# GpSimd computes the low half of every third weight unit in the mixers of the second block

## The edit

In the mixers of the second block the low half of units 6, 9, 12, ..., 54 (17 of the 56) is computed by GpSimd instead of VectorE, with the same operation on the same operands. GpSimd executes in order, and its new work stands between its old: units 6 to 15 ahead of `ret_rstd`, 18 to 39 ahead of the 16 tiles `after`, 42, 45 and 48 behind them, 51 and 54 behind the powers for the norm of the ssd branch.

```diff
+        def by_pool(pos):
+
+            block, l, u = next((b, l, pos - first_unit[b, l, "m"]) for b, l, name in reversed(stages)
+                               if name == "m" and (pos >= first_unit[b, l, "m"] or (b, l) == (0, 0)))
+            return block == 1 and 6 <= u < 57 and u % 3 == 0
+
...
+            def split(pos):
+
+                slot, n = unit_count(pos)
+                pool.wait_ge(hi_split[slot], n)
+                at, _ = raw_count(pos)
+                n = width(pos)
+                nc.gpsimd.tensor_tensor(w_lo[:, at, 0:n], raw[:, at, 0:n], w_hi[:, slot, 0:n].bitcast(F32),
+                                        ALU.subtract).then_inc(unit_split[slot], 1)
+
+            def splits(l, u0, u1):
+
+                for pos in range(first_unit[1, l, "m"] + u0, first_unit[1, l, "m"] + u1):
+                    if by_pool(pos):
+                        split(pos)
+
...
                         if block and name == "m":
+                            splits(l, 6, 18)
                             pool.wait_ge(ret_var_ready, l + 1)
                             nc.gpsimd.tensor_tensor(ret_rstd, ret_var, minus_half[:, :], ALU.pow) \
                                 .then_inc(ret_rstd_ready, 1)
+                            splits(l, 18, 42)
                             pool.wait_ge(da_ready, l + 1)
                             slot, n = used_count(first_unit[1, l, "m"] + 39)
                             pool.wait_ge(unit_used[slot], n)
...
                                     .then_inc(after_ready, 1)
+                            splits(l, 42, 51)
                             pool.wait_ge(mean_ready, mean_count(1, l, "s"))
                             nc.gpsimd.tensor_tensor(rp[:, :], ms[:, 2:4], minus_half[:, 0:2], ALU.pow) \
                                 .then_inc(rs_ready, 1)
+                            splits(l, 51, 57)
...
             def split(pos):
 
-                if pos >= last_unit:
+                if pos >= last_unit or by_pool(pos):
                     return
```

## The computation

```python
def second_block(x, ...):
    ...
    for l in range(DEPTH):                      # DEPTH = 2
        x = x + 0.5 * rmsnorm(swiglu_2(rmsnorm(x, ffn1_pre_g[l]), ...), ffn1_post_g[l])
        h = rmsnorm(x, mix_pre_g[l])
        (z, xbc, dt_raw, rq, rk, rv, rg, aq, ak, av, gate) = jnp.split(h @ w_in[l], offsets, axis=-1)
        y_ssd = ssd_mixer(z, xbc, dt_raw, conv_w[l], conv_b[l], ...)
        y_ret = retention_mixer(rq, rk, rv, rg, ret_gn_g[l], cos, sin)
        y_att = swa_sink_attention(aq, ak, av, attn_sinks[l], band_bias, band_mask)
        ys = jnp.stack([y_ssd, y_ret, y_att], axis=2)
        branch = jnp.einsum('blmc,mcd->blmd', ys, w_branch[l])
        gates = jax.nn.sigmoid((gate + b_gate[l]).reshape(bsz, L, N_BRANCH, D_MODEL))
        y = jnp.sum(gates * branch, axis=2) @ w_out[l]
        x = x + rmsnorm(y, mix_post_g[l])
        x = x + 0.5 * rmsnorm(swiglu_2(rmsnorm(x, ffn2_pre_g[l]), ...), ffn2_post_g[l])
    return x
```

## Where the time went without the edit

| quantity | value |
|---|---|
| median of 3 runs | 2566.43 us |
| profiled execution, its own time | 2563.43 us |
| its span | 2561.6 us |
| TensorE matmul (PE) busy | 2529.7 us, 99% |
| VectorE (DVE) busy | 1490.2 us, 58% |
| ScalarE (ACT) busy | 1246.1 us, 49% |
| GpSimd (POOL) busy | 81.7 us, 3% |
| low halves on DVE, line 1600 | 418 of them, 952.0 us in all, 2282 ns each |
| chain that ended last | PE 95%, DVE 4%, ACT 1% |

### Profiler output for the unedited kernel

How to read it: one execution, slowest core, us unless ns; L and a number is a source line. 1 busy time by engine, 2 the same in 40 slices (tenths; PEclk the granted TensorE clock), 3 DMA queues, 4 the chain that set the end, 5 groups by cost and what they waited for, 6 DMA issues and landing times.

```text
span 2561.6 us, 30041 instructions
## 1 busy us (share of the span) xinstructions
PE 2529.7 (99%) x12182; PEld 2109.2 (82%) x12182; DVE 1490.2 (58%) x1647; ACT 1246.1 (49%) x1632; POOL 81.7 (3%) x103
## 2 busy tenths in 40 slices
PE   7999999999999999999999999999999999999999
PEld 6888888888888888788888888888888888888887
DVE  5445664554456654654657586654644566576654
ACT  5445554454455544544555555544544556554543
POOL 0000000000000000000000020000000000020000
PEclk9999999999999999999999999999999999999999
DMA  7775455555654555566544543565656544534553
GB/s 229 210 244 178 148 181 181 191 184 184 222 181 139 178 193 182 196 220 204 185 159 146 172 147 132 184 192 180 192 190 204 190 148 148 173 132 149 190 191 120
DMA packets 309849, 459.09 MB, mean 179 GB/s; under 512 B 18208, under 2 KB 207952, under 8 KB 309456
## 3 DMA queue, kind: packets, MB, share of 16 engines
q1 hardware_dynamic: 306960, 452.90, 54.2%
q10 hardware_dynamic: 2752, 4.26, 0.7%
HBM read 452.91 MB, written 4.19 MB: 178 GB/s over the span
## 4 chain that ended last, share of the span: by engine, by line
PE 95%; DVE 4%; ACT 1%; issue 1%; DMA 0%; DVEq 0%; ACTq 0%; POOL 0%
PE acc L635 49%; PE work L635 37%; PE work L642 3%; DVE field L2081 1%; PE acc L874 1%; DVE w_lo L1600 1%; PE work L841 1%; PE work L859 1%; PE work L670 0%; DVE xt_lo L1624 0%; DVE h L1665 0%; PE work L1113 0%; PE acc L1129 0%; PE acc L1127 0%; PE work L1114 0%
## 5 line engine op out<-in xcount | busy, mean ns | idle before, releaser
L1600 DVE TENSOR_TENSOR w_lo<-raw,w_hi 128x2048 fp32r<-128x2048 f32 x418 | 952.0, 2282 | 640.8 <-ACT w_hi L1179 640.5
L1179 ACT CAST w_hi<-raw 128x2048 fp32r<-128x2048 f32 x418 | 793.8, 1904 | 385.0 <-PE work L635 172.9
L635 PE MATMUL work<-w_hi,xt_hi 128*128 128x512 f32 x1408 | 558.2, 396 | 10.2 <-DVE w_lo L1600 5.4
L635 PE MATMUL work<-w_hi,xt_lo 128*128 128x512 f32 x1408 | 549.9, 391 | 0.0
L635 PE MATMUL work<-w_lo,xt_hi 128*128 128x512 f32 x1408 | 549.1, 390 | 0.0
L635 PE MATMUL acc<-w_hi,yt_hi 128*128 128x512 f32 x1088 | 428.1, 393 | 0.0
L635 PE MATMUL acc<-w_hi,yt_lo 128*128 128x512 f32 x1088 | 424.1, 390 | 0.0
L635 PE MATMUL acc<-w_lo,yt_hi 128*128 128x512 f32 x1088 | 423.5, 389 | 0.0
L635 PE MATMUL acc<-w_hi,xt_hi 128*128 128x512 f32 (+2 forms) x864 | 337.4, 391 | 7.8 <-DVE field L1845 6.3
L635 PE MATMUL acc<-w_hi,xt_lo 128*128 128x512 f32 (+2 forms) x864 | 331.0, 383 | 0.0
L635 PE MATMUL acc<-w_lo,xt_hi 128*128 128x512 f32 (+2 forms) x864 | 330.8, 383 | 0.0
(11 more groups left out here) (159 smaller groups left out, 1636.4 us busy)
## 6 DMA issues: line engine op xcount, KB each, us to landing
raw<-ffn_w_dram SPq DMA_DIRECT2D x264, 512.0 KB, 4.4
raw<-w_in_dram SPq DMA_DIRECT2D x208, 512.0 KB, 4.5
raw<-w_ffn_in_dram SPq DMA_DIRECT2D x176, 512.0 KB, 4.7
raw<-w_ffn_out_dram SPq DMA_DIRECT2D x88, 512.0 KB, 4.4
raw<-w_branch_dram SPq DMA_DIRECT2D x48, 512.0 KB, 4.1
raw<-w_out_dram SPq DMA_DIRECT2D x32, 512.0 KB, 4.2
bias<-b_gate_dram SPq DMA_DIRECT2D x10, 512.0 KB, 6.8
raw<-w_branch_pool_dram SPq DMA_DIRECT2D x8, 512.0 KB, 4.0
```

Of the source, the lines that this page charges most:

```text
L635: last = nc.tensor.matmul(out, x[:, kt, k], y, start=start and n == 0, stop=stop and n == 2)
L1179: nc.scalar.copy(w_hi[:, slot, 0:n], raw[:, at, 0:n]).then_inc(hi_split[slot], 1)
L1600: nc.vector.tensor_tensor(w_lo[:, at, 0:n], raw[:, at, 0:n], w_hi[:, slot, 0:n].bitcast(F32), ALU.subtract).then_inc(unit_split[slot], 1)
```

## Forecast, written ahead of the run

TensorE was taken to bound the kernel, busy for 2529.7 of 2561.6 us. Unit 42 was to add about 4.5 us a layer, 9 us in all, the other sixteen units nothing: 2575.5 us, range 2568.5 to 2585 us.

## Timing with the edit

Slower: a run takes 0.86% more time than it did.

The kernel became slower: 2587.99 us against 2566.09 us (medians of four runs each), a ratio of 1.0086 with a 95% interval of 1.0074 to 1.0098. That is 21.9 us. The profiled execution after took 2588.61 us, its span 2586.8 us. The two profiled executions lie 25.2 us apart, more than the medians, mostly because the one before (2563.43 us) is 2.7 us under its median.

A forecast was written before the change was run, and what follows sets the result against it.

The forecast's parts named there:

- A lighter VectorE: Second block's mixers: 17 low halves fewer free some 39 us a layer on VectorE, at most 3.2 us on the path.
- Unit 42: Low half on GpSimd behind `after`: TensorE resumes 2 to 6 us later, about 4.5 us a layer, 9 us in all.
- The estimate of 3 to 6 us for GpSimd's subtraction: One low half of 2048 columns on GpSimd takes 3 to 6 us, scaled from the fastest `after` of 256 columns.
- The other sixteen units have two to three units of slack: Moved units except 42: each has two to three units of slack of some 6 us each, so no wait is expected.

## Review

### Why the prediction was right about slower and wrong about how much

**The main cause.** The change made the kernel 21.9 us slower because three of the 17 low halves of each mixer came too late from GpSimd, those of units 6, 9 and 42. In each mixer TensorE waited for them 1.8, 1.8 and 7.5 us where it had waited 3.2 us in all at these places, and around most of these waits its granted clock fell from 1.00 to 0.50 for some microseconds. With units 6, 9 and 42 given back to VectorE, and the 14 others of a mixer left on GpSimd, the kernel took 2566.77 us, a ratio of 1.0003 (0.9994 to 1.0012) to the kernel before. Unit 42 given back alone made 2578.89 us, units 6 and 9 alone 2575.91 us; the two gains, 9.1 and 12.1 us, add up to the 21.2 us that all three give.

**A lighter VectorE: no gain, as said, but it hardly became lighter.** The prediction said that TensorE bounds the kernel, that moving 17 low halves frees some 39 us of VectorE a layer, and that at most a wait of 3.2 us a layer could come back. That there was nothing to gain held: with the three late units taken out of the change the time was unchanged, and the wait of 3.2 us was still there. The 39 us a layer did not hold: the low halves that VectorE lost had taken 78 us in both layers, and its busy time fell by 16.1 us, as its other operations became longer.

**Unit 42: right in mechanism, and in size partly by luck.** It was to be late behind the 16 tiles `after`, which GpSimd computes first, with TensorE resuming 2 to 6 us later than before, likely 4.5. It resumed 4.3 us later (a wait of 7.5 for one of 3.2 us), and `after` became 2.2 us shorter (13.56 for 15.74 us) where 2 were expected. Giving unit 42 back alone saved 9.1 us, where 9 were counted. The luck is in the clock, which the sum left out: by the traces unit 42 cost 5.2 us in one layer and 6.5 in the other. The estimate of 3 to 6 us for GpSimd's subtraction held too: 4959 ns on average. The Trainium skill, GPSIMD Engine Reference, section 3.1, gives 4497 ns for a `tensor_tensor` add of 2048 float32 columns on GpSimd and 2293 ns on VectorE; the traces agree, with a minimum of 4531 ns on GpSimd and a median of 2292 ns on VectorE.

**"The other sixteen units have two to three units of slack": the step that failed.** The prediction gave each of these units two to three times 6 us and expected no wait from them. That was an average from the four slots, not read at each unit. In the trace before, VectorE had unit 6 ready only 1.05 us before TensorE's first product of it, and unit 9 only 0.44 us before. ScalarE rounds the high halves of both only behind an eviction, and unit 6 also follows two units of 1088 columns instead of 2048, so TensorE gets to it soon. At unit 6 GpSimd needed 2.8 us more than VectorE and was late by 1.8 us; unit 9 was late by 1.8 us too. Units 6 and 9 given back to VectorE made the kernel 12.1 us faster, which is nearly all of the 12.5 us by which it exceeded the 2575.5 us of the forecast. The other 14 units did have the slack: with only them on GpSimd no wait for GpSimd was left.

**The clock: a term that was left out.** The sum counted waits at their length. After the wait of 1.8 us for unit 6 in the first mixer, the granted clock was 0.50 (1.2 GHz) from 1271 to 1274 us while TensorE was at work, and across this wait the kernel fell 3.6 us further behind the kernel before, twice the wait. In the second mixer the clock stayed at 1.00 behind the same wait, and the loss was 2.0 us. When units 6 and 9 were given back, four waits of 1.8 us (7.2 us) disappeared and the time fell by 12.1 us. The clock was not set by itself in a run, and what decides whether it falls behind a wait stays open.

**What fell in the experiments.** It seemed that unit 42 was late only because it queued behind `after`. With unit 42 moved ahead of `after` on GpSimd, the kernel took 2593.27 us, not less: GpSimd now held up VectorE's convolution, which stands before a gated product that TensorE needs, and TensorE waited 10.3 us for that instead. With unit 45 also taken off GpSimd there, the wait fell to 6.1 us and the time to 2582.32 us. In this stretch neither order is free, because VectorE's convolution and GpSimd's work compete and both are awaited.

### What to carry to other kernels

Slack is read unit by unit: before an operation goes to an engine that is twice as slow, find for each instance when its input is ready and when its consumer asks, above all behind short units, where the input itself is made late, and at places where the slower engine has other work. Moving work to GpSimd need not free VectorE by the moved time, since an operation of VectorE with two operands in SBUF stands still while a subtraction of GpSimd runs; here 78 us moved and VectorE's busy time fell by 16 us. A low half on GpSimd that TensorE does not need yet can still stop TensorE by way of VectorE. A new wait of a TensorE that has been busy should be priced both without and with a stretch at half clock behind it: here waits of 1.8 us cost 2.0 us without that stretch and 3.6 with it.

### What the runs showed of the hardware that was not expected

- An operation of VectorE that reads two operands from SBUF stops until GpSimd's running subtraction has ended. In the kernel after, a `tensor_tensor` of 1024 columns that takes 1.23 us took 5.48 us, ending 1.1 us after GpSimd's subtraction at 1269.83 us; a low half on VectorE took 6.58 us. The 24 operations of the convolution took 23.96 us beside two subtractions and `after`, 19.72 us beside one and `after`.
- Two operands are not needed for it: beside a subtraction a copy of 256 columns within SBUF took 4.67 us instead of 0.29, and a `tensor_scalar` of 32 columns 4.60 instead of 0.17. Operations that read PSUM ran on, 0.68 us each beside unit 45 on GpSimd, and so did reductions of 512 columns from SBUF, 0.69 us with and without GpSimd.
- The Trainium skill, SBUF — State Buffer, section "SBUF: two separate sides", describes the port pair that VectorE and GpSimd share as an exclusive lock held for a whole instruction, which also takes in VectorE operations with two SBUF inputs against a GpSimd operation that reads SBUF. These traces agree: 4714 ns for one operation of the convolution with a median of 604 ns.
- The granted clock fell behind waits of only 1.8 us, and it fell when TensorE was already at work again: at unit 6 of the first mixer it was 1.00 during the wait, 0.78 in the microsecond after it, then 0.50 for three. It did so behind 10 of the 16 waits of 1.8 us in four traces (the kernel after, with unit 42 given back, with unit 42 ahead of `after`, and the last with unit 45 given back) and stayed at 1.00 behind the other six.
